# Prompt attention of a hybrid decoder step: order of transposes, closing transposes and values in TensorE's round

## The edit

On TensorE the values of pair p-1 move from between the two heads' transposes of pair p to the end of the round, behind the closing transposes. On ScalarE the copy of a finished macro's sums, which needs these values, moves behind the copies of the second head. The instructions, their shapes and the ring's order are as before.

```diff
@@ TensorE, round p
                         scores(u)
-                    for u in pair_of(p)[:1]:
-                        pe.wait_ge(exp_done, u + 1)
-                        turn(u)
-                    if 0 <= p - 1 < NP:
-                        values(p - 1)
-                    for u in pair_of(p)[1:]:
+                    for u in pair_of(p):
                         pe.wait_ge(exp_done, u + 1)
                         turn(u)
                     if p - 2 in ENDS:
                         natural(ENDS[p - 2])
                     if p - 3 in ENDS:
                         mix(ENDS[p - 3])
+                    if 0 <= p - 1 < NP:
+                        values(p - 1)
@@ ScalarE, round p
                     for u in pair_of(p + 1)[1:]:
                         exponent(u)
+                    for u in pair_of(p)[1:]:
+                        copies(u)
                     if p - 1 in ENDS:
                         macro = ENDS[p - 1]
                         act.wait_ge(summed, summed_through(last_pair(macro)))
                         CLOSE_ACT.done(nc.scalar.copy(outT[:, macro % 2].rearrange("p k n -> p (k n)"), outs), ("out", macro))
-                    for u in pair_of(p)[1:]:
-                        copies(u)
```

## What the kernel has to compute

```python
def attend_block(t_pos, q_n, gates, q_f, cq, kw, vw, w_pos, kc, vc, c_end, ovl, ksb, vsb, kf, vf, ck, rel_bias):
    ...
    lc = jnp.einsum('bqgrd,bcgd->bgrqc', qg, kc) * scale + t5_bias_2d(dist_c, rel_bias)
    pc = masked_softmax(lc, dist_c >= 0)
    o_c = jnp.einsum('bgrqc,bcgd->bqgrd', pc, vc)
    ...
    ps = masked_softmax(ls, (dist_s >= 0)[:, :, None])
    o_s = jnp.einsum('bgrqm,bgqmd->bqgrd', ps, vs_sel)
    ...
    pw = masked_softmax(lw, valid_w)
    o_w = jnp.einsum('bgrqk,bkgd->bqgrd', pw, vw)
    o_n = g[:, :, 0] * o_c + g[:, :, 1] * o_s + g[:, :, 2] * o_w
    ...
    lf = jnp.einsum('bqhd,bkhd->bhqk', q_f, kf) * scale + decay
    pf = masked_softmax(lf, k_pos[None, :] <= t_pos[:, None])
    o_f = jnp.einsum('bhqk,bkhd->bqhd', pf, vf)
```

## The kernel as it stood

| what | value |
| --- | --- |
| time before, median of 3 | 1857.74 us (1855.8 to 1865.88) |
| span of the profiled execution | 1854.2 us |
| PE busy | 1747.8 us (94%) |
| DVE busy | 1038.1 us (56%) |
| ACT busy | 690.4 us (37%) |
| POOL busy | 253.9 us (14%) |
| first and last transpose of probabilities (L1958) start | 583.5 and 987.0 us |
| stretch 580 to 990 us: PE, DVE, ACT busy | 384.81, 288.87, 247.62 us |
| transposes L1958 | 848 |
| value matmuls L1985 | 1632 |

### Its profile

One profiled execution on the slowest core, in us unless ns is written; L12 is line 12 of the kernel. 1 busy time (PEld: TensorE's weight loads), 2 busy tenths in 40 slices (PEclk: granted clock), 3 DMA queues, 4 the chain that ended last, 5 costly groups with the idle time before them and its releaser, 6 DMA issues. The chain is left out here.

```text
span 1854.2 us, 35707 instructions
## 1 busy us (share of the span) xinstructions
PE 1747.8 (94%) x13749; PEld 1547.9 (83%) x13749; DVE 1038.1 (56%) x1987; ACT 690.4 (37%) x1363; POOL 253.9 (14%) x565
## 2 busy tenths in 40 slices
PE   8999998999885999999998999999999999999998
PEld 7999998776563667666676879999999999999998
DVE  4532331125343777767676557775666664665665
ACT  5110011123232666565666552133333333344343
POOL 3000033500511313242321000000000000000000
PEclk9999999999896999999998999999999999999998
DMA  5537856735999003040201224132222225231112
GB/s 156 179 116 161 225 141 121 231 115 205 310 317 225 27 22 83 2 103 1 92 1 41 93 86 129 58 97 77 70 89 73 70 70 187 105 124 55 46 41 105
DMA packets 143984, 206.34 MB, mean 111 GB/s; under 512 B 23689, under 2 KB 101944, under 8 KB 143762
## 3 DMA queue, kind: packets, MB, share of 16 engines
q1 hardware_dynamic: 113938, 143.37, 25.0%
q0 software_dynamic: 16480, 52.41, 9.4%
q10 hardware_dynamic: 13408, 8.42, 2.1%
HBM read 163.11 MB, written 45.20 MB: 112 GB/s over the span
## 5 line engine op out<-in xcount | busy, mean ns | idle before, releaser
L2036 ACT ACTIVATE probs<-psum,neg_max 128x640 f32<-128x640 f32 (+7 forms) x192 | 137.9, 718 | 117.8 <-DVE neg_max L2173 112.9
L183 PE MATMUL psum<-h_parts,down_hi 128*128 128x352 f32 x528 | 171.6, 325 | 5.9 <-DVE h_parts L3152 4.3
L183 PE MATMUL psum<-x_hi,w_hi 128*128 128x352 f32 x528 | 170.7, 323 | 1.3 <-issue 1.3
L184 PE MATMUL psum<-h_parts,down_hi 128*128 128x352 f32 x528 | 170.5, 323 | 0.0
L185 PE MATMUL psum<-h_parts,down_lo 128*128 128x352 f32 x528 | 170.5, 323 | 0.0
L184 PE MATMUL psum<-x_lo,w_hi 128*128 128x352 f32 x528 | 170.4, 323 | 0.0
L185 PE MATMUL psum<-x_hi,w_lo 128*128 128x352 f32 x528 | 170.4, 323 | 0.0
L183 PE MATMUL psum<-hf_hi,op_hi 128*128 128x264 f32 x576 | 163.5, 284 | 0.6 <-DVE silu L3133 0.6
L185 PE MATMUL psum<-hf_hi,op_lo 128*128 128x264 f32 x576 | 163.5, 284 | 0.0
L184 PE MATMUL psum<-hf_lo,op_hi 128*128 128x264 f32 x576 | 163.3, 284 | 0.0
L1958 PE MATMUL psum<-ident,probs 128*128 128x128 f32 x848 | 139.4, 289 | 6.6 <-ACT probsT L2046 5.1
(11 more groups left out here) (432 smaller groups left out, 4162.8 us busy)
## 6 DMA issues: line engine op xcount, KB each, us to landing
fox_ring<-in_cache_fox_kv SPq DMA_DIRECT2D x128, 256.0 KB, 6.0
zT<-z_stage SPq DMA_DIRECT2D x22, 528.0 KB, 2.9
w_ring<-in_w_in POOLq DMA_DIRECT2D x22, 512.0 KB, 5.5
down_ring<-in_w_ffn_down SPq DMA_DIRECT2D x44, 256.0 KB, 2.7
raw<-in_w_ffn_gate SPq DMA_DIRECT2D x9, 1024.0 KB, 7.8
raw<-in_w_ffn_up SPq DMA_DIRECT2D x9, 1024.0 KB, 5.3
h_dram<-stage POOLq DMA_DIRECT2D x8, 1056.0 KB, 6.0
nsa_page<-in_cache_nsa_kv POOLq DMA_DIRECT2D x64, 128.0 KB, 6.2
```

The source lines that it names most:

```text
L183: nc.tensor.matmul(dst, w_hi, x_hi, start=start, stop=False, skip_group_check=onto)
L184: nc.tensor.matmul(dst, w_hi, x_lo, start=False, stop=False, skip_group_check=onto)
L2036: nc.scalar.activation(probs[:, u % 4, 0:n], slot_of(u), ACT.Exp, bias=neg_max[:, u % 4:u % 4 + 1], scale=1.0, accum_out=denom[:, m % 2, a ...
```

## Measured

Slower: a run takes 1.2% more time than it did.

The changed kernel took 1883.74 us (median of 4, 1879.51 to 1884.52), the kernel before 1860.92 us (median of 4 on the same chip): ratio 1.012, 95% interval 1.010 to 1.014. It is slower by 1.2%, some 23 us.

A forecast was written before the change was run, and what follows sets the result against it. The prediction took the attention stage to be set by TensorE with a loop through VectorE and ScalarE; -12 us from copies and weighing under the values and +5 us for the ring gave -7 us, 1850 us, range 1832 to 1867.

The forecast's parts named there:

- +5 for the ring: Wide pairs need four of three psum places; the fourth entry waits for the first's copy, 0.1 us net each, 5 us.
- -12 for VectorE's earlier work: At 31 macro closes, copy and weighing fit under the values: some 18 us, perhaps two thirds reaching TensorE, -12 us.
- TensorE sets the stage with a loop through the other engines: Attention stage, 583 to 988 us: scores, maximum, exponential, psum slot back; TensorE stands 26.0 us before scores.
- The strongest way to the other side: Maxima run ahead of copies; fourth entry stalls 0.5 us in 48 wide rounds, half the gain kept: +24 - 9, about 1872 us.

## Looking back

### Why the prediction was wrong

The prediction was 1850 us, 0.4% faster, with a range of 1832 to 1867 us. The kernel took 1883.74 us, 1.2% slower. The main cause lies in the 48 rounds whose pair has 5 to 8 key tiles and so needs four places of the three-place psum ring ("wide" rounds). There TensorE reaches the fourth group of transposes before the first has been copied out, and the values, which used to fill that time, now stand behind it. TensorE's idle time before transposes rose from 6.6 to 29.6 us, while the attention stage grew by 23.4 us. Two runs show it from both ends. With the values moved back across that one group of transposes the idle time was 5.8 us and the ratio to the kernel before 1.002 (0.9999 to 1.0041). With the values left last and only the ring emptied sooner the idle time was 4.7 us and the ratio 1.0021 (1.0007 to 1.0035), while the same earlier copies without the change gave 1.0027, so they are no gain by themselves.

The forecast sum was -7 us, +5 for the ring and -12 for VectorE's earlier work. The first term measured +23 us, and of the second nothing is seen; these two misses, 18 and 12 us, lead from -7 to the measured +23 us.

**That the ring of three would hurt a wide pair: right, its size wrong.** The prediction put 0.1 us on each of 48 wide rounds, 5 us in all. The profile shows 23.0 us more idle time before transposes, 0.48 us for each of the 48. This term failed, and it was sized from an unfit example: a round with 8 key tiles, the widest, where the first copy ended 0.14 us before the second head's transposes. One round of 8 tiles in the changed kernel, which has no wait at all:

```profile
798.02 2.04 PE L1958 MATMUL psum<-ident,probs 128*128 128x128 f32 x16
...
798.77 0.58 ACT L2043 COPY probsT<-psum 128x512 f32<-128x512 f32 x1
```

Sixteen transposes run without a gap: their weight loads take 1.80 us together, 0.11 us each, so that twelve of them, three full places, end near 799.37 (an estimate), about when the copy ends, at 799.35. A pair of 7 tiles has only 11 transposes ahead of the fourth place, and a pair of 5 tiles has 9 (4 + 1 + 4). A round of 5 tiles in the changed kernel:

```profile
787.50 1.20 PE L1958 MATMUL psum<-ident,probs 128*128 128x128 f32 x9
...
788.11 0.47 ACT L2033 ACTIVATE probs<-psum,neg_max 128x256 f32<-128x256 f32 x1 [0.55 <-DVE neg_max L2170]
...
788.58 0.74 ACT L2043 COPY probsT<-psum 128x512 f32<-128x512 f32 x2
...
789.20 0.14 PEld L1958 LDWEIGHTS psum<-ident,probs 128*128 128x128 f32 x1 [0.73 <-ACT probsT L2043]
789.21 0.33 PE L1958 MATMUL psum<-ident,probs 128*128 128x128 f32 x1 [0.50 <-ACT probsT L2043]
```

The nine end early. The copy begins over 1 us after they began, because ScalarE first takes an exponential of the next pair and stands 0.55 us for its maximum. A single tile then waits: its weight load 0.73 us, its matmul 0.50 us. TensorE's idle time before the fourth group, added up over all 48 wide rounds of the two profiles:

| key tiles of the pair | rounds | before | after | more, per round |
| --- | --- | --- | --- | --- |
| 5 | 24 | 0.35 us | 17.09 us | 0.70 us |
| 6 | 8 | 5.98 us | 8.85 us | 0.36 us |
| 7 | 8 | 0.00 us | 2.46 us | 0.31 us |
| 8 | 8 | 0.00 us | 0.93 us | 0.12 us |

The price that was forecast for every wide round, 0.1 us, is that of the widest alone; the 24 rounds of 5 tiles carry 16.7 of the 23 us. The number of transposes ahead of the fourth group does not settle the wait by itself: the rounds of 6 tiles stand longest, 1.1 us each, and 0.75 us of that was there before the change.

**That copies and weighing under the values would return 12 us: wrong.** The waits did move as described, VectorE's before its copies from 51.2 to 13.7 us. But the maxima were not late on account of them. At the close of a macro (three pairs whose sums are closed together) the prediction had VectorE's last copy and its weighing of the sums delay the next maxima. In the kernel before:

```profile
773.84 1.99 PE L1949 MATMUL psum<-k_slc,q_nsa 64*128 64x512 f32 x8
...
775.03 0.42 DVE L2133 CUSTOM_DVE_ANT_0 psum<-psum,bias 128x256 f32<-128x256 f32 x1
```

The first maximum starts 1.19 us after the scores began, with weighing in between. After the change, with VectorE free:

```profile
791.92 1.99 PE L1949 MATMUL psum<-k_slc,q_nsa 64*128 64x512 f32 x8
...
793.10 0.43 DVE L2130 CUSTOM_DVE_ANT_0 psum<-psum,bias 128x256 f32<-128x256 f32 x1 [2.17 <-PE psum L1949]
```

It is 1.18 us again, and VectorE idled 2.17 us until the scores were there. At this close copy and weighing had been running in the time that the scores took anyway, and nothing was to be had. Over the stage VectorE's wait for scores went from 48.3 to 107.8 us: the freed time was only renamed. The gain should have shown before scores, and it did not; the wait that the prediction read there, 26.0 us, was 30.6 us after the change. It was also read too large: it is idle time of weight loads, and the matmuls behind them stood less than half as long, first before, then after the change:

```profile
PE psum L1949 <- ACT probs L2036: 11.7, 19, 2.1
```

```profile
PE psum L1949 <- ACT probs L2033: 12.3, 22, 1.0
```

**That TensorE sets the stage with a loop through the other engines: right.** The loss needs TensorE's new order: ScalarE's half of the change alone gave a ratio of 1.000 (0.9987 to 1.0013). And how soon the other engines empty the ring decides what that order costs, 1.2% or 0.2%. Whether the values stand before or behind the closing transposes matters little: with the values ahead of them, but still behind both heads' transposes, the ratio was 1.0139 (1.0116 to 1.0163).

**The strongest way to the other side, 1872 us, had the mechanism and the size of the wait.** It had the fourth entry stall 0.5 us in 48 wide rounds, 24 us, which is what the profile shows. It still set 9 us of gain against that, half of 18 us and not half of the 12 us that the forecast counted for TensorE, and no gain is seen.

Two statements of the Trainium skill bear on this. The first is from the page "PSUM — Partial Sum Buffer", section Specifications (TRN2): there are 8 banks of 512 FP32 values. The kernel's code uses eight such banks, four for the two score slots, three for the ring and one for the sums, and a fourth place was not tried. The second is from the same page of the Trainium skill, section Engine vs sequencer instructions: matmuls start and complete in program order. The trace agrees: in a 7-tile round the values of the preceding pair did not start before the waiting transposes had run (785.58, then 786.05). Nothing else held them: in the run that issued them ahead of the fourth group, the idle time before that group in rounds of 7 tiles was 0.00 us instead of 2.46 us.

Still open: the new order in wide rounds alone took 1892.78 us (ratio 1.0168, 1.0145 to 1.0191), 9 us more than with narrow rounds changed too. TensorE's idle time in the stage hardly differs, 49.9 against 49.0 us; its busy time does, 386.8 against 378.2 us, and why is not shown. In company with changed wide rounds the new order of narrow rounds thus helps. With the values ahead of the fourth group in wide rounds, and the narrow rounds in the new order, the median was no faster than the kernel before; its profiled run had the lower of TensorE's two clock levels for 36.3 us of the stage, the kernel before for 14.6 us, so a small gain could be hidden there.

### What to carry to other kernels

Work of an engine that stands between two uses of a ring may be what covers the ring's latency; before it is moved, count the entries of a round against the places, and compare the copy's end with the end of the work that then stands ahead of the first reused place. Do this for every width of the loop, the narrowest that still overruns the ring first, as one round's rows can show the case that fits: here the rounds of 5 tiles, half of the 48, carried 16.7 of the 23 us, and the example was one of 8. An engine's wait is worth something only if what it does next was ready: look when its next input was there.
